# Late chunks of a delta rule: filling placed by a table of stage room, inverse blocks copied by GpSimd, values transposed earlier

## The edit

The filling of the last four chunks is dealt out by estimated microseconds for each piece (`LATE_US`, 1.72 otherwise) and a table of weights for each stage (`LATE_ROOM`), in place of `cost` and `SLOW`. VectorE and ScalarE do their part of a stage's filling after the work of the next stage. In the first four chunks every unit counts 1 and stage G gets none, so that each of the other 17 stages gets one. The six ScalarE copies of each group that carry the diagonal 32x32 blocks into the full inverse (four into TT, two into Tf) leave stage u5 and are made by GpSimd, with a semaphore `blocks` that x6 waits for. In all chunks but 4 and 7 (`V_LATE`) the values are transposed in stage KS in place of u5, and their difference is taken in x5 in place of x6.

```diff
-SLOW = {"kk": 2, "KS": 2, "TR": 2, "Kv": 2}
-CHUNK_WEIGHTS = (1.3, 1, 1, 0.8)
+LATE_US = {"v": 5.45, "hT": 0.44, "q": 1.8, "qs": 0.86, "mix": 0.9, "sgT": 0.44}
+LATE_ROOM = {"G": 0, "tk": 1.5, "kk": 1.5, "KS": 3.4, "x5": 1.7, "u5": 1.7, "x6": 1.7, "u6": 1.7, "TR": 1.7, "Kv": 1.7,
+             "xp": 1.0, "up": 2.0}
+CHUNK_WEIGHTS = (1.15, 1, 1, 0.85)
...
+def late_cost(piece):
+
+    return LATE_US.get(piece[0].kind, 1.72)
...
-    fill = spread_over([(u, 0) for u in ffn[1]], range(NCH), {}, [1] * NCH)
-    fill.update(spread_over(mid[:-KEPT], range(NCH, 2 * NCH), SLOW, CHUNK_WEIGHTS))
+    fill = spread_over([(u, 0) for u in ffn[1]], range(NCH), {"G": 0}, [1] * NCH, lambda piece: 1)
+    fill.update(spread_over(mid[:-KEPT], range(NCH, 2 * NCH), LATE_ROOM, CHUNK_WEIGHTS, late_cost))
...
+        V_LATE = (NCH, LAST)
...
+            def diagonal_blocks(c):
+                for g in range(2):
+                    pool.wait_ge(ds["T"], (c * 5 + 4) * 2 + g + 1)
+                    for q in quad[0:2]:
+                        copy(dn["Tf", g][q, :, q], dn["Tc", g][q, :, :])
+                    for q in quad:
+                        last = copy(dn["TT", g][q, :, q], dn["TTc", g][q, :, :])
+                    last.then_inc(ds["blocks"], 1)
+
             for n in filter(by_pool, range(len(plan.kts))):
                 u = plan.kts[n][0]
+                if u is U["k", 1, 0, 0]:
+                    for c in range(NCH):
+                        diagonal_blocks(c)
...
+            diagonal_blocks(NCH)
             pool.wait_ge(pr["hT"], NB)
             pool.wait_ge(pr["xn"], DT)
...
+            for c in range(NCH + 1, 2 * NCH):
+                diagonal_blocks(c)
             pool.wait_ge(pr["zw"], 1)
...
                     elif s == "u5":
-                        act.wait_ge(ds["T"], (c * 5 + 4) * 2 + g + 1)
-                        for b, q in enumerate(quad):
-                            A(dn["TT", g][q, :, q], dn["TTc", g][q, :, :], ACT.Copy)
-                        for b in range(2):
-                            A(dn["Tf", g][quad[b], :, quad[b]], dn["Tc", g][quad[b], :, :], ACT.Copy)
                         act.wait_ge(ds["u5"], dv(c, g))
...
+                        if c in V_LATE:
+                            act.wait_ge(ds["tv"], dv(c, g))
+                            A(B("V"), bank[g, 1], ACT.Copy).then_inc(ds["V"], 1)
+                    elif s == "KS" and c not in V_LATE:
                         act.wait_ge(ds["tv"], dv(c, g))
                         A(B("V"), bank[g, 1], ACT.Copy).then_inc(ds["V"], 1)
...
+            behind = []
             for c in range(NCH, 2 * NCH):
                 for s in STAGES:
                     stage(c, s)
-                    for u, part in fill[c, s]:
+                    for u, part in behind:
                         mid_piece(u, part)
-
+                    behind = fill[c, s]
+            for u, part in behind:
+                mid_piece(u, part)
...
-                elif s == "x6":
+                elif s == ("x6" if c in V_LATE else "x5"):
                     for g, B in both:
                         dve.wait_ge(ds["eKS"], dv(c, g))
                         dve.wait_ge(ds["V"], dv(c, g))
...
+            def values(c, g):
+                for hd in range(HG):
+                    last = nc.tensor.transpose(bank[g, 1][:, hd, :], vf[:, HG * g + hd, own_chunk(c)], ident[:, :])
+                last.then_inc(ds["tv"], 1)
+
...
+                        if c not in V_LATE:
+                            pe.wait_ge(ds["NT"], dv(c, g))
+                            values(c, g)
...
+                        if c not in V_LATE and l == 1:
+                            pe.wait_ge(ds["V"], dv(c, g))
...
                     elif s == "x6":
                         pe.wait_ge(ds["T5"], dv(c, g))
+                        pe.wait_ge(ds["blocks"], dv(c, g))
                         pe.wait_ge(ds["V"], dv(c, g))
```

More of the change, by code:

```diff
@@ L134, in cost, with spread_over @@
     return {"k": 4, "v": 4, "gate": 4, "up": 4, "down": 4, "q": 2}.get(u.kind, 1 if s is not None else 0.4)
-def spread_over(pieces, chunks, stages, chunk_weights):
+def late_cost(piece):
+    return LATE_US.get(piece[0].kind, 1.72)
+def spread_over(pieces, chunks, stages, chunk_weights, cost=cost):
     places = [(c, s) for c in chunks for s in STAGES]
@@ L317, in build @@
             "G", "D", "tk", "Kd", "kk", "NT", "L0", "TT", "T", "qk", "AT", "qS", "qd", "tv", "V",
-            "KS", "eKS", "Rr", "xp", "X", "up", "x5", "X5", "u5", "T5", "x6", "X6", "u6", "T6", "TR", "vn", "o", "Kv",
+            "KS", "eKS", "Rr", "blocks", "xp", "X", "up", "x5", "X5", "u5", "T5", "x6", "X6", "u6", "T6", "TR", "vn", "o", "Kv",
             "S")}
@@ L511, in _ @@
                     nc.gpsimd.memset(dn[n, g][:, :, :], 0.0).then_inc(delta_zero, 1)
-            tt = nc.gpsimd.tensor_tensor
+            tt, copy = nc.gpsimd.tensor_tensor, nc.gpsimd.tensor_copy
+            def diagonal_blocks(c):
[6 more added lines that the diff above has]
+                    last.then_inc(ds["blocks"], 1)
             for n in filter(by_pool, range(len(plan.kts))):
                 u = plan.kts[n][0]
+                if u is U["k", 1, 0, 0]:
+                    for c in range(NCH):
+                        diagonal_blocks(c)
                 if u is U["ab", 0, 0, 0]:
@@ L1405, in stage @@
                     pe.wait_ge(masks_r, 2)
-                if s == "u5" and c % NCH == 0:
+                if s == ("u5" if c in V_LATE else "KS") and c % NCH == 0:
                     pe.wait_ge(cv["silu"], conv_index[U["v", c // NCH, HEADS - 1, 0]] + 1)
@@ L1482, in stage @@
                         last.then_inc(ds["u5"], 1)
-                        for hd in range(HG):
-                            last = nc.tensor.transpose(bank[g, 1][:, hd, :], vf[:, HG * g + hd, t], ident[:, :])
-                        last.then_inc(ds["tv"], 1)
+                        if c in V_LATE:
+                            values(c, g)
                     elif s == "x6":
                         pe.wait_ge(ds["T5"], dv(c, g))
+                        pe.wait_ge(ds["blocks"], dv(c, g))
                         pe.wait_ge(ds["V"], dv(c, g))
```

## The program it belongs to

```python
def gated_delta_rule_chunked(q, k, v, beta, log_alpha):
    ...
    a_mat = jnp.where(strict, beta[..., :, None] * kk * decay, 0.0) + jnp.eye(CHUNK, dtype=f32)
    rhs = jnp.concatenate([v * beta[..., None], k * (beta * jnp.exp(g))[..., None]], axis=-1)
    sol = lax.linalg.triangular_solve(a_mat, rhs, left_side=True, lower=True, unit_diagonal=True)
    u, w = sol[..., :dv], sol[..., dv:]
    ...
    def step(state, xs):
        qd, kd, u_c, w_c, qk_c, gl = xs
        v_new = u_c - jnp.einsum("bhcd,bhde->bhce", w_c, state)
        o = (jnp.einsum("bhcd,bhde->bhce", qd, state)
             + jnp.einsum("bhij,bhje->bhie", qk_c, v_new))
        state = state * gl[..., None, None] + jnp.einsum("bhcd,bhce->bhde", kd, v_new)
        return state, o
...
def hybrid_mixer(h, ...):
    n = rmsnorm(h, norm_w)
    proj = n @ w_in
    ...
    merged = jax.nn.sigmoid(gate_a) * y_a + jax.nn.sigmoid(gate_b) * y_b
    return merged @ w_out
```

## The kernel as it stood

| what | value |
|---|---|
| median time | 1479.94 us |
| span of the profiled execution, slowest core | 1467.0 us (all cores 1452.7 to 1467.0) |
| TensorE matmul busy | 1376.6 us (94%) |
| VectorE, ScalarE, GpSimd busy | 777.5 (53%), 599.6 (41%), 108.0 us (7%) |
| chain that ended last | TensorE 84%, VectorE 7%, ScalarE 5% |
| GpSimd subtraction, 128x1024 | 2341 ns each |
| DMA | 113 GB/s read over the span |
| TensorE's listed waits, 505 to 900 us (first four chunks) | 4.2 + 2.5 + 0.9 + 0.5 us |

### Its profile

The page is one execution under the profiler, slowest core; times in us unless marked ns, Lnnn a source line. Parts: engine busy times, 40 slices in busy tenths (PEclk is TensorE's granted clock), DMA queues, the critical chain, the costliest instruction groups (busy, mean ns, idle before and its releaser), DMA issues.

```text
span 1467.0 us, 25289 instructions; the slowest of 8 cores (1452.7 to 1467.0 us)
## 1 busy us (share of the span) xinstructions
PE 1376.6 (94%) x10778; PEld 1088.7 (74%) x10778; DVE 777.5 (53%) x1267; ACT 599.6 (41%) x934; POOL 108.0 (7%) x78
## 2 busy tenths in 40 slices
PE   4999999999999899999999999999978898988997
PEld 3888888888777787887887887777767565655785
DVE  4443444345677764444453354557764442418897
ACT  5231232133475723412431432536614342235885
POOL 1000000000384000000000000033400000000000
PEclk9999999999999999999999999999978988989999
DMA  4333223322422222222222222222234444428996
GB/s 140 115 101 101 90 97 101 100 89 76 163 81 89 71 77 73 74 82 73 73 77 80 76 72 70 62 80 72 67 98 153 146 127 148 130 103 275 318 328 225
DMA packets 47343, 167.74 MB, mean 114 GB/s; under 512 B 5280, under 2 KB 5424, under 8 KB 47232
## 3 DMA queue, kind: packets, MB, share of 16 engines
q1 hardware_dynamic: 45648, 161.04, 34.6%
q0 software_dynamic: 1296, 4.56, 1.1%
q10 hardware_dynamic: 288, 0.52, 0.1%
HBM read 165.58 MB, written 0.52 MB: 113 GB/s over the span
## 4 chain that ended last, share of the span: by engine, by line
PE 84%; DVE 7%; ACT 5%; issue 2%; DMA 2%; SPq 0%; DVEq 0%; ACTq 0%
PE acc L1279 21%; PE acc L1280 20%; PE acc L1281 20%; PE acc L1328 5%; PE acc L1299 2%; PE acc L1301 2%; PE acc L1300 2%; PE aux L1463 2%; DVE w_lo L847 1%; PE aux L1453 1%; ACT w_hi L561 1%; PE aux L1505 1%; DMA w_raw<-in_w_dn 1%; PE aux L1413 1%; PE acc L1313 1%
## 5 line engine op out<-in xcount | busy, mean ns | idle before, releaser
L561 ACT ACTIVATE w_hi<-w_raw 128x1024 fp32r<-128x1024 f32 (+1 forms) x252 | 261.9, 1043 | 593.8 <-PE acc L1281 564.5
L1279 PE MATMUL acc<-xh,w_hi 128*128 128x512 f32 (+1 forms) x976 | 396.2, 406 | 25.1 <-DVE w_lo L847 13.3
L1280 PE MATMUL acc<-xl,w_hi 128*128 128x512 f32 (+1 forms) x976 | 384.8, 394 | 0.0
L1281 PE MATMUL acc<-xh,w_lo 128*128 128x512 f32 (+1 forms) x976 | 384.4, 394 | 0.0
L847 DVE TENSOR_TENSOR w_lo<-w_raw,w_hi 128x1024 fp32r<-128x1024 f32 (+1 forms) x218 | 258.9, 1202 | 63.8 <-ACT w_hi L561 63.3
L1279 PEld LDWEIGHTS acc<-xh,w_hi 128*128 128x128 f32 (+1 forms) x976 | 185.1, 190 | 71.6 <-issue 19.3
L1281 PEld LDWEIGHTS acc<-xh,w_lo 128*128 128x128 f32 (+1 forms) x976 | 185.2, 190 | 40.9
L1280 PEld LDWEIGHTS acc<-xl,w_hi 128*128 128x128 f32 (+1 forms) x976 | 185.6, 190 | 39.8 <-issue 2.8
L524 POOL TENSOR_TENSOR w_lo<-w_raw,w_hi 128x1024 fp32r<-128x1024 f32 (+1 forms) x34 | 79.6, 2341 | 951.5 <-ACT w_hi L561 951.5
L1279 PE MATMUL acc<-hh,w_hi 128*128 128x512 f32 x352 | 141.0, 401 | 0.0
L1280 PE MATMUL acc<-hl,w_hi 128*128 128x512 f32 x352 | 138.1, 392 | 0.0
(11 more groups left out here) (278 smaller groups left out, 1596.6 us busy)
## 6 DMA issues: line engine op xcount, KB each, us to landing
w_raw<-in_w_gate SPq DMA_DIRECT2D x44, 512.0 KB, 3.5
w_raw<-in_w_up SPq DMA_DIRECT2D x44, 512.0 KB, 3.5
w_raw<-in_w_gu SPq DMA_DIRECT2D x44, 512.0 KB, 9.3
w_raw<-in_w_mix SPq DMA_DIRECT2D x40, 512.0 KB, 4.1
w_raw<-in_w_down SPq DMA_DIRECT2D x32, 512.0 KB, 3.5
w_raw<-in_w_dn SPq DMA_DIRECT2D x22, 512.0 KB, 13.2
w_raw<-in_w_k SPq DMA_DIRECT2D x16, 512.0 KB, 3.5
w_raw<-in_w_v SPq DMA_DIRECT2D x16, 512.0 KB, 3.4
```

The source lines that it names most:

```text
L561: A(his[b][:, 0:w], raws[r][:, 0:w], ACT.Copy).then_inc(w_hi_done, 1)
L1279: MM(o, hi[:, k, :], a[:, k, part], start=(k == 0), stop=False)
L1280: MM(o, hi[:, k, :], z_[:, k, part], start=False, stop=False)
L1281: last = MM(o, lo[:, k, :], a[:, k, part], start=False, stop=(k == kt - 1))
```

## A guess before measuring

It took TensorE, busy for 94% of the span, to bound the kernel. Terms of 6 + 9 + 2 + 2 + 4 = 23 us, less about 2 us for new waits, gave 1459 us, range 1443 to 1474.

## On the chip

Faster: a run takes 3.2% less time than it did.

The changed kernel takes 1430.53 us (median of four runs, 1420.1 to 1436.14). Its ratio to the kernel before is 0.9676, with a 95% interval of 0.9626 to 0.9727: 3.2% faster. The profiled execution, the fastest of the four (1420.1 us), spans 1418.2 us in place of 1467.0. The median of the kernel before rose to 1486.3 us with one more run, as a disturbed run of 1547.23 us is among the four; the ratio leaves that run out.

The account below looks back on a forecast made before the run.

Parts of the forecast that it names:

- within 2%: Whole kernel: the outcome given chance 0.71, beside 0.25 for faster and 0.04 for slower by over 2%.
- the 4 us for the first four chunks: First four chunks: one unit at each stage but G replaces a bare stage; 4 of 8.1 us waits won.
- the 4 us for the filling and the vector work of the last four: Last four chunks: 2 us from dn_Xc waits, mostly chunk 4, and 2 us from filling bare links of chunks 5 to 7.
- 6 us for those waits: x6 in the late chunks: copies, and values in chunks 5 and 6, leave ScalarE's chain; 6 us off the dn_V waits.
- 9 us for the lower clock behind them: Late chunks behind the x6 stop: granted clock 0.80 and 0.77; 9 us taken back over four chunks.
- the fourth chunk to be like the others: Late chunks: the clock loss behind the x6 stop was assumed alike in the fourth, within the 9 us.
- A copy of 32x128 was put at 0.3 to 0.5 us: GpSimd: a copy of 128 columns estimated at 0.3 to 0.5 us from its 2.34 us subtraction, hidden by the filling.
- the rival forecast of a slow GpSimd: Late chunks: GpSimd copies take some 1 us each, x6 waits 5 us or more, time near 1490 us; no separate chance.
- The 2 us that were set against the gain for new waits: Whole sum: about 2 us taken off the 23 us gain for new waits on the GpSimd copies.
- 2 us for chunk 4: dn_Xc waits, mostly chunk 4: convolution of a late value head moves a stage later, before another link; only 2 us won.
- 2 for the bare links of chunks 5 to 7: Chunks 5 to 7: spreading the filling over bare links gives 2 us.
- The prediction's reading of chunk 4: Chunk 4: a late value head's convolution precedes the chain in VectorE's queue; a stage later it stands before another link.

## Looking back

### Why the prediction was wrong

It forecast 1459 us, a gain of about 21 us, and within 2%; measured is a ratio of 0.9676, 3.2% faster, 48.8 us less in the profiled execution. The direction was right, and the forecast gain less than half of the measured one. Two terms of the sum failed: the 4 us for the first four chunks, where 18.5 were measured, and the 4 us for the filling and the vector work of the last four, where 13.0 came on top of the copies. All figures are of the slowest core of a profiled execution, unless they are called medians of the eight cores.

**The main cause.** The largest single part of the gain is the six copies of inverse blocks for each group of heads that left ScalarE; it is not the greater half. Moved to GpSimd alone, in an otherwise unchanged kernel, they made it 1.7% faster (ratio 0.9827, 0.9783 to 0.9870), 22.6 us in the traces of the chunks (18.3 in the last four, 4.2 in the first half; medians 18.0 and 4.4). Put back on ScalarE in the changed kernel they cost 1.0%, some 15 us (medians 11.0 and 4.1). So the rest of the change without the copies brought 2.2%. Part of the gain can be had by either: in the kernel before TensorE stood 9.3 us at x6, the stage in front of which ScalarE made the copies, and with the rest of the change but the copies on ScalarE still 5.9. The second part is the filling of the first half, one unit at each stage but the first: with the old placement put back, the first half took 552.5 us in place of 539.5 (medians 550.4 and 539.8). Then come the later vector work and the late filling: undone one at a time, they made the last four chunks 7.6 and 3.6 us longer by the medians.

**The copies, right in the mechanism and near in size.** The prediction saw that TensorE stopped in each late chunk at x6 for ScalarE, took 6 us for those waits and 9 us for the lower clock behind them, 15 in all. Measured with the copies alone: 6.8 us less idle time and 11.5 us less busy time for the same matmuls, 18.3 in the last four chunks. In chunk 6 a stop of 2.13 us was followed by 18.35 us at a granted clock of 0.73, where four matmuls took 3.78 us; without the stop they took 1.98. That is the lower of the two levels (1.2 GHz) for much of the stretch against the upper (2.4). The Trainium skill, "TensorE: Matmul & The Clock Gate", section "What's actually happening", says that the array falls to half its rate when it has idled and that activity releases it; the trace agrees, with 3.78 against 1.98 us. Two readings behind the term were loose. Its list of waits ended at 1270 us, 13 us into the last chunk; over all four chunks the waits at x6 were 9.3 us in five stops, two of them in chunk 5, and not 7.9 in one for each chunk. And it took the fourth chunk to be like the others, but there the stop of 1.38 us was followed by 9.0 us at a granted clock of 1.00.

**GpSimd's copies, right.** A copy of 32x128 was put at 0.3 to 0.5 us and is 0.29 us at the median and 0.92 at most in the changed kernel; ScalarE's was 0.31. No wait of x6 for them is listed in the changed kernel, and the rival forecast of a slow GpSimd did not happen. The 2 us that were set against the gain for new waits were not paid.

**The first half, wrong.** The prediction took 4 us for it: half of 8.1 us of waits, and no clock. Three things failed. The list of waits ended at 900 us, while chunk 3 runs on to 962 and had 3.8 us more (1.6 for dn_Xc, 2.2 for dn_V). Nearly all of the waits went away, not half of them: TensorE's idle time in the half fell from 13.9 to 2.2 us. And no term stood for the clock behind a stop, though the same prediction had one for the late chunks: the busy time for the same matmuls fell from 544.2 to 537.3 us. Together that is 18.5 us. With the old filling of the half back, 8.1 us of idle time and 4.9 of busy time came back, 13.0 in all; with the copies back on ScalarE, 4.3.

**The late filling and the later vector work, wrong in size.** The prediction took 2 us for chunk 4 and 2 for the bare links of chunks 5 to 7, 4 in all. The last four chunks gained 13.0 us more than with the copies alone (235.3 to 222.3), of which 9.8 are idle time; by the medians it is 15.0 us. Undone one by one in the changed kernel, the old late filling cost 3.0 us in the trace and nothing in the time (0.9673 against 0.9676), and vector work not later cost 6.6 us, 4.8 of them in chunk 4. The values transposed earlier brought nothing in these chunks (0.9633 without that step). The prediction's reading of chunk 4 held: the stops of 4.72 and 3.70 us behind a late value head are stops of 3.52 and 3.04 at another link now. What it left out is the rest of chunk 4, which had waits of 1.6, 2.5 and 1.8 us at x5, u5 and x6 and a granted clock of 0.80, now 0.89. How the 13 us divide between the late filling and the later vector work stays open: the single steps come to 9.6 us (11.2 of 15.0 by the medians), and the two were not taken out together.

### What to carry to other kernels

A stop of TensorE can cost more than its listed wait. In chunk 6 of the kernel before, a stop of 2.1 us brought 4.8 us of slower matmuls behind it on the slowest core, and the copies' 18.3 us in the last chunks were 6.8 idle and 11.5 clock. The price is not fixed: about the same stop, 2.1 to 2.5 us on each of the eight cores, was followed by anything from almost no loss to 4.8 us, as the stretch from it to the next chunk took 16.5 to 21.2 us, against 14.2 on all eight with the copies moved. So price a short wait that comes back in every chunk with a range for the clock of the stretch behind it, in every part of the kernel that has one, take the waits over the whole stretch that the change touches, and read a small difference from the median of the cores. Small copies that don't need the order of the chain belong on an engine that has nothing else to do there; and once the wait is gone, other ways around it may be worth little more: here the transposes moved earlier brought nothing to the last four chunks.

### What was not expected of the hardware

GpSimd is about as quick as ScalarE at a small copy. The median for 32x128 is 286 to 288 ns against 308, but some copies took 0.65 to 0.92 us, so that all 96 together took 31.9 us in the changed kernel against 29.5 on ScalarE. Its subtraction of 128x1024, an operation of two inputs, takes 2406 ns where VectorE's takes 1221 (the 2341 ns shown before the change is a mean with two of half the width). The Trainium skill, "GPSIMD Engine Reference", section "4.1 Engine selection", calls its operations of two inputs about twice as slow as VectorE's and those of one roughly line-rate. The trace agrees with the first, 1.97 times; for the second it has only ScalarE's copies of the same shape beside GpSimd's, and none of VectorE.
